# Dealing an expert's token slots over the partitions in runs of four instead of blocks of eight

## The chip, the cores and the metric

One core of one Trainium2 chip runs the whole layer as one program. The metric is device time in microseconds (us) of that core, the median of several executions.

## What is computed

A residual block on 512 tokens of width 1024: a projection, two token mixers (a gated linear recurrence and an attention over selected keys), an output projection and a LayerNorm, then a mixture of 64 experts and a second LayerNorm. The change lies in the mixture of experts:

```python
scores = jax.nn.sigmoid((t @ w_router).astype(jnp.float32))     # 512 x 64
...                                                            # 8 experts chosen for each token
def expert(acc, xs):
    wg, wu, wd, g = xs                                         # 1024x256, 1024x256, 256x1024, 512
    h = jax.nn.silu(t @ wg) * (t @ wu)
    return acc + g[:, None] * (h @ wd), None
routed, _ = lax.scan(expert, jnp.zeros_like(t), (w_e_gate, w_e_up, w_e_down, gates.T))
```

Each token goes to 8 of the 64 experts, so 4096 pairs of token and expert are worked on, 64 for an expert on average. Evaluated on the reference's inputs, an expert has between 41 and 84 tokens.

## The kernel before

**Stages.** Up to about 350 us the kernel does the mixers, the router and the first shared-expert work. Then eight *bodies* follow (`BODIES = 8`), and then a closing stage that adds up every token's eight rows and normalises.

**A body** handles 8 experts in six *rounds* (`ROUNDS = 6`). A round fills the 128 partitions with tokens: 96 slots (`CAP`, partitions 0 to 95) belong to one expert, its *own* expert, and 32 slots (`QUAD`, partitions 96 to 127) to a third of a fourth expert, the *tail*. Three rounds so serve four experts, and six rounds eight. No expert has over 96 tokens here, so eight bodies are the whole work.

**What a round does.** VectorE compares each token's place in its expert's list (`pos_x`, 0, 1, 2, ... in token order) with a constant for each slot, `slot_own` (L1290) or `slot_tail` (L1292). TensorE turns the match into a token number and a result row for each slot. GpSimd (L645) then gathers the tokens' rows of 4 KB from `h_rows` into `xg`, one per partition. A slot whose place is beyond the expert's last token gets an index out of bounds, and its row is skipped. TensorE transposes the rows (L1809), multiplies by gate and up weights (L1824, 64 matmuls), transposes the hidden values (L1724), and multiplies by the down weights (L1847, 32 matmuls). ScalarE and VectorE (L1324) copy the result to `y_sb`, and GpSimd (L661) scatters its rows of 4 KB to `y_rows` in HBM, again without the empty slots. So a body gathers about 512 rows and scatters as many.

**Weights.** SyncE's queue loads 3 MB for each expert: gate (L435), up (L436), down (L439), each as a tile of 128 partitions with 8 KB in each. There are three buffers for own experts and two for tails. A load is issued when its buffer's last reader is done (waits at L520 and after), so SyncE's queue holds several loads at any time. At the end of a half of three rounds an own and a tail buffer come free together.

**The end.** As result rows are complete, SyncE loads them from `y_rows` (L487, 20 loads, 16.8 MB in all). The last four loads wait for the last scatter. VectorE (L1370) and TensorE (L1921) add them, then the LayerNorm and the stores (L560, L563) follow.

**Slot order.** What the change touches is only which place of the list a partition takes: the constants `slot_own` and `slot_tail`, written once at the start by GpSimd (L602, L604).

Of the kernel before, what the change touches and what calls it, by code (L numbers as in the profile page):

```python
# [33 lines left out]
CAP = 96  # L34
MAXC = -(-SEQ // CAP)
RING = 7
QUAD = 32
# [7 lines left out]
def hybrid_block(nc, x, w_in, hg_lb_logits, hg_norm_g, q_norm_g, w_q_up, w_qidx_up, kv_norm_g, w_kv_up,  # L45
# [5 lines left out]
    with ExitStack() as ctx:  # L51
        def sb(name, shape, dt=F32):
            return ctx.enter_context(nc.sbuf_tensor(name, shape, dt))
# [19 lines left out]
        SLOT_AT = [(0, 4096), (EW, EW + 4096), (2 * EW, 2 * EW + 4096), (22528, 22528 + 4096), (18432, 31360)]  # L73
        w_gu = [at(g, 2, KD, DE) for g, _ in SLOT_AT]
        w_dn = [at(d, 2, DM) for _, d in SLOT_AT]

        w_lat = at(6144, KD, 452)
# [89 lines left out]
        slot_own = sb("slot_own", [P, CAP])  # L167
        slot_tail = sb("slot_tail", [P, 3, QUAD])
# [183 lines left out]
        def pe_unit(pe, name):  # L352

            n = number[name]
            if n >= RING:
                _, read_by, count = units[n - RING]
                pe.wait_ge(S[read_by], count)
            return ps[:, n % RING, :]
# [209 lines left out]
        def _(pool):  # L568
            link = linker(pool, "link_p")
            g = nc.gpsimd  # L570
# [21 lines left out]
                            pattern=[[-1, P]], channel_multiplier=1).then_inc(S["consts"], 1)  # L592
            for dst, src in small:
                pool.dma_start(dst, src, allow_slow_non_contiguous=True).then_inc(S["ld_small"], 16)
            g.affine_select(out=lower[:], in_=lower[:], compare_op=ALU.is_gt, fill=0.0, base=0,
                            pattern=[[1, P]], channel_multiplier=-1)
            g.affine_select(out=before[:], in_=before[:], compare_op=ALU.is_gt, fill=0.0, base=0,
                            pattern=[[1, NG], [-1, NG]], channel_multiplier=0)
            g.iota(dist[:], pattern=[[-1, SEQ]], base=SEQ - P, channel_multiplier=1,
                   allow_small_or_imprecise_dtypes=True)  # L600

            g.iota(slot_own[:].rearrange("p (b i) -> p b i", i=8), pattern=[[1, CAP // 8], [CAP // 8, 8]], base=0,  # L602
                   channel_multiplier=0, allow_small_or_imprecise_dtypes=True)
            g.iota(slot_tail[:].rearrange("p j (b i) -> p j b i", i=8), pattern=[[1, 3], [3, QUAD // 8], [CAP // 8, 8]],  # L604
                   base=0, channel_multiplier=0, allow_small_or_imprecise_dtypes=True)
            g.iota(tok_id[:], pattern=[[P, NT]], base=0, channel_multiplier=1, allow_small_or_imprecise_dtypes=True)
            g.memset(keep[:].rearrange("p (c s) -> p c s", s=CHUNK)[:, :, 0:1], 0.0).then_inc(S["consts"], 1)
# [13 lines left out]
            for h in range(HG):  # L621
# [3 lines left out]
                                     pattern=[[0, NT], [1, P]], channel_multiplier=-1))  # L625
# [1336 lines left out]
```

## Time and profile before

| | us |
|---|---|
| median of 3 runs | 1014.12 |
| lowest, highest | 1013.74, 1015.01 |
| the profiled execution, its own time | 1010.93 |
| span of that execution | 1009.2 |
| TensorE busy | 951.2 (94%) |
| VectorE, ScalarE, GpSimd busy | 371.2, 235.1, 134.4 |

All rows below come from the one profiled execution. Its own time is 1.7 us above its span and 3.2 us below the median. A busy TensorE is not by itself TensorE at its best: one reads the length of a repeated piece of work when nothing disturbs it, and compares it with the others. The share of the DMA engines is a mean over the 16 of them. A mean hides which of them is late, while a weight load has landed only when the slowest of the 16 has done its part.

### The profile page before, as it was taken

Reading aid. Unit: us, or ns where it says so; the run is one execution under the profiler, and the core shown is the slowest. Engines: PE = TensorE matmul, PEld = TensorE weight load, DVE = VectorE, ACT = ScalarE, POOL = GpSimd, SP = SyncE. Lnnn points to the kernel's source line nnn. Section 1 sums busy time; section 2 is a strip of 40 time slices with the busy share of each in tenths; the row PEclk is TensorE's granted clock in tenths of the full one; section 3 lists DMA queues with packets and bytes.
Section 4 is the critical chain, followed back from the end, with each engine's and each line's share of the span. In section 5 each row is a group of like instructions: output and inputs, shape, how many; then the busy total and the mean of one; then the engine's idle time right before and its main releaser. Section 6 shows DMA issues by size and latency. Waiting matters only on the chain.

```text
span 1009.2 us, 17383 instructions
## 1 busy us (share of the span) xinstructions
PE 951.2 (94%) x6758; PEld 422.8 (42%) x6758; DVE 371.2 (37%) x951; ACT 235.1 (23%) x470; POOL 134.4 (13%) x153
## 2 busy tenths in 40 slices
PE   7999999988999989999999998998998999998985
PEld 4444488753456533333333332333332433332332
DVE  1057895485363752222221111211211221110468
ACT  1224712353231111111211111211211221111112
POOL 3000321010000101111121110210210121110000
PEclk9999999989999989999999998999998999999998
DMA  8014123026003878999999999999999999999982
GB/s 296 1 42 168 54 72 125 1 84 260 1 1 139 327 287 322 405 384 412 400 392 411 386 395 371 383 392 386 388 398 371 382 395 416 397 394 417 368 358 121
DMA packets 60809, 285.15 MB, mean 283 GB/s; under 512 B 9920, under 2 KB 20416, under 8 KB 33888
## 3 DMA queue, kind: packets, MB, share of 16 engines
q1 hardware_dynamic: 46656, 250.90, 62.5%
q0 software_dynamic: 14112, 33.68, 8.7%
q8 instruction: 28, 0.46, 0.2%
q14 instruction: 13, 0.11, 0.0%
HBM read 271.96 MB, written 29.36 MB: 299 GB/s over the span
## 4 chain that ended last, share of the span: by engine, by line
PE 65%; DMA 21%; DVE 9%; issue 2%; ACT 1%; SPq 1%; DVEq 0%; POOLq 0%; ACTq 0%
PE ps L1824 25%; DMA arena<-in_w_e_up 15%; PE ps L1847 12%; PE ps L1675 6%; PE ps L1508 5%; PE ps L1593 4%; PE ps L1809 3%; DMA arena<-in_w_e_down 2%; DMA arena<-y_rows 2%; DVE arena L1028 2%; DVE top L1026 2%; DMA arena<-in_w_in 1%; PE ps L1645 1%; PE ps L1655 1%; PE ps L1921 1%
## 5 line engine op out<-in xcount | busy, mean ns | idle before, releaser
L1824 PE MATMUL ps<-arena 128*32 128x512 f32 x3072 | 350.6, 609 | 17.8 <-DMA arena<-in_w_e_up 16.7
L690 ACT ACTIVATE arena<-ps 128x512 f32<-128x512 f32 (+5 forms) x260 | 139.4, 575 | 291.7 <-PE ps L1847 148.5
L1824 PEld LDWEIGHTS ps<-arena 128*32 128x32 f32 x3072 | 96.1, 112 | 229.9 <-issue 210.0
L1847 PE MATMUL ps<-arena 128*32 128x512 f32 x1536 | 173.6, 592 | 0.9 <-DMA arena<-in_w_e_down 0.9
L1317 DVE SCALAR_TENSOR_TENSOR arena<-ps,slot_v,arena 128x256 f32<-128x256 f32 x48 | 23.2, 484 | 302.5 <-ACT arena L889 302.5
L661 POOL DMA_INDIRECT y_rows<-arena,idx_s x48 | 48.6, 1013 | 472.3 <-DVE arena L1324 472.3
L1847 PEld LDWEIGHTS ps<-arena 128*32 128x32 f32 x1536 | 49.6, 110 | 114.9 <-issue 114.9
L889 ACT ACTIVATE arena<-ps 128x256 f32<-128x256 f32 x48 | 18.4, 384 | 324.0 <-PE ps L1824 324.0
L1508 PE MATMUL ps<-arena 128*128 128x512 f32 x176 | 78.5, 603 | 2.9 <-DMA arena<-in_w_in 2.9
L1324 DVE COPY arena<-ps 128x512 f32<-128x512 f32 x48 | 33.2, 692 | 120.6 <-PE ps L1847 120.6
L1809 PEld LDWEIGHTS ps<-ident,arena 128*128 128x128 f32 x384 | 46.5, 194 | 42.4 <-issue 38.9
L1593 PE MATMUL ps<-arena 128*128 128x256 f32 x256 | 57.5, 381 | 2.0 <-ACT arena L729 1.9
L1809 PE MATMUL ps<-ident,arena 128*128 128x128 f32 x384 | 55.6, 288 | 3.8 <-DVE arena L1186 2.6
L1675 PE MATMUL ps<-arena 128*128 128x512 f32 x128 | 56.9, 598 | 0.4 <-issue 0.4
L1508 PEld LDWEIGHTS ps<-arena 128*128 128x128 f32 x176 | 33.8, 194 | 45.2 <-issue 45.2
L1593 PEld LDWEIGHTS ps<-arena 128*128 128x128 f32 x256 | 47.8, 190 | 9.7 <-issue 3.3
L645 POOL DMA_INDIRECT arena<-h_rows,idx_g x45 | 45.5, 1011 | 40.4 <-DVE idx_g L1307 26.8
L1675 PEld LDWEIGHTS ps<-arena 128*128 128x128 f32 x128 | 23.8, 191 | 29.1 <-issue 29.1
L1370 DVE TENSOR_TENSOR arena<-arena 128x1024 f32<-128x1024 f32 x22 | 26.9, 1223 | 17.0 <-DMA arena<-y_rows 16.6
L791 ACT ACTIVATE arena<-arena,nmax 128x128 f32<-128x128 f32 (+3 forms) x32 | 17.7, 554 | 49.4 <-DVE nmax L1103 49.4
L1026 DVE MAX8 top<-arena 128x8 f32<-128x256 f32 (+2 forms) x48 | 26.9, 560 | 1.4
L1290 DVE TENSOR_TENSOR arena<-slot_own,arena 128x384 bf16<-128x384 f32 x48 | 26.7, 557 | 1.0 <-issue 0.4
(268 smaller groups left out, 721.3 us busy)
## 6 DMA issues: line engine op xcount, KB each, us to landing
arena<-in_w_e_gate SPq DMA_DIRECT2D x64, 1024.0 KB, 10.0
arena<-in_w_e_up SPq DMA_DIRECT2D x64, 1024.0 KB, 22.2
arena<-in_w_e_down SPq DMA_DIRECT2D x64, 1024.0 KB, 21.8
arena<-y_rows SPq DMA_DIRECT2D x12, 1024.0 KB, 20.0
arena<-in_w_in SPq DMA_DIRECT2D x8, 1024.0 KB, 5.2
arena<-in_w_out SPq DMA_DIRECT2D x2, 2048.0 KB, 9.4
arena<-y_rows SPq DMA_DIRECT2D x8, 512.0 KB, 16.3
arena<-in_x SPq DMA_DIRECT2D x4, 512.0 KB, 5.2
```

Source lines behind the costliest of these rows:

```text
L645: pool.indirect_dma_start(out=xg[:, r % XBUF, :], out_offset=None, in_=h_rows, in_offset=bass.IndirectOffsetOnAxis(ap=idx_g[:, r:r + 1], a ...
L661: pool.indirect_dma_start(out=y_rows, out_offset=bass.IndirectOffsetOnAxis(ap=idx_s[:, r:r + 1], axis=0), in_=y_sb[:, r % XBUF, :], in_off ...
L690: return a.activation(o, i, ACT.Copy)
L1026: link(v.max(top8[:], cur[:, 0:n]))
L1324: v.tensor_copy(y_sb[:, r % XBUF, 512:1024], ps[:, 6, :]).then_inc(S["y_v"], 1)
L1370: ins = v.tensor_tensor(o, o, y_in[t, k][:, j], ALU.add)
L1508: last = m(o, w[:, k], xT[:, k], start=k == 0, stop=k == KD - 1)
L1593: last = m(o[:, 0:256], xT[:, k, t * P:(t + 1) * P], w_blk[b][:, k], start=k == 0, stop=k == KD - 1)
L1675: last = m(o, oT[:, k, t * P:(t + 1) * P], w_o[:, k, half * 512:(half + 1) * 512], start=k == 0, stop=k == KD - 1)
L1809: last = nc.tensor.transpose(ps[:, k // 4, (k % 4) * P:(k % 4 + 1) * P], xv[:, k], ident[:])
L1824: last = m(ps[c * QUAD:(c + 1) * QUAD, 2 + i2(r), :], xgT[:, i2(r), k * P + c * QUAD:k * P + (c + 1) * QUAD], w[:, :, k], start=k == 0, st ...
L1847: last = m(ps[c * QUAD:(c + 1) * QUAD, 5 + half, :], heT_x[:, i2(r), k * P + c * QUAD:k * P + (c + 1) * QUAD], w[:, k, half * 512:(half + ...
```

## The change

The places of the list are dealt over the partitions in another order. Before, partition 8b + i (b from 0 to 11, i from 0 to 7) of the own slots takes place b + 12i. After, the 96 own slots are 24 runs of four partitions, and the i-th partition of a run takes the run's number in the order of dealing plus 24i. The runs of partitions 0 to 31 come first in that order, those of 64 to 95 second, those of 32 to 63 third. The tail slots change alike, from 4 blocks of eight (j + 3b + 12i) to 8 runs of four (j + 3b + 24i). Both orders name every place once.

```diff
-            g.iota(slot_own[:].rearrange("p (b i) -> p b i", i=8), pattern=[[1, CAP // 8], [CAP // 8, 8]], base=0,
-                   channel_multiplier=0, allow_small_or_imprecise_dtypes=True)
-            g.iota(slot_tail[:].rearrange("p j (b i) -> p j b i", i=8), pattern=[[1, 3], [3, QUAD // 8], [CAP // 8, 8]],
+            for blocks, turn in ((0, 0), (1, 2), (2, 1)):
+                g.iota(slot_own[:, blocks * 32:(blocks + 1) * 32].rearrange("p (b i) -> p b i", i=4),
+                       pattern=[[1, 8], [24, 4]], base=8 * turn, channel_multiplier=0,
+                       allow_small_or_imprecise_dtypes=True)
+            g.iota(slot_tail[:].rearrange("p j (b i) -> p j b i", i=4), pattern=[[1, 3], [3, 8], [24, 4]],
                    base=0, channel_multiplier=0, allow_small_or_imprecise_dtypes=True)
```

What this does to a list of 64 tokens, the average, in the own slots:

| partitions | places before | filled before | places after | filled after |
|---|---|---|---|---|
| 0 to 3 | 0, 12, 24, 36 | 4 | 0, 24, 48, 72 | 3 |
| 4 to 7 | 48, 60, 72, 84 | 2 | 1, 25, 49, 73 | 3 |
| 8 to 11 | 1, 13, 25, 37 | 4 | 2, 26, 50, 74 | 3 |
| 12 to 15 | 49, 61, 73, 85 | 2 | 3, 27, 51, 75 | 3 |

On GpSimd, the only engine whose instructions change, the piece of the start where the constants are written stands so before (the names are tiles in on-chip memory):

```order
L597 AFFINE_SELECT before<-before 128x64
L599 IOTA dist 128x512
L602 IOTA slot_own 128x96
L604 IOTA slot_tail 128x96
L606 IOTA tok_id 128x4
L607 MEMSET keep 128x8
```

And so in the changed kernel:

```order
L597 AFFINE_SELECT before<-before 128x64
L599 IOTA dist 128x512
L604 IOTA slot_own 128x32 x3
L607 IOTA slot_tail 128x96
L609 IOTA tok_id 128x4
L610 MEMSET keep 128x8
```

Nothing moved but that three short writes of `slot_own` stand in the place of one; all that follows has its order, and line numbers that are 3 higher.

## Rows read from the trace of the kernel before

**Rows 1.** The page, the span in 40 equal slices.

```profile
PE   7999999988999989999999998998998999998985
DMA  8014123026003878999999999999999999999982
GB/s 296 1 42 168 54 72 125 1 84 260 1 1 139 327 287 322 405 384 412 400 392 411 386 395 371 383 392 386 388 398 371 382 395 416 397 394 417 368 358 121
```

**Rows 2.** The page, DMA queues: packets, MB, share of 16 engines' span.

```profile
q1 hardware_dynamic: 46656, 250.90, 62.5%
q0 software_dynamic: 14112, 33.68, 8.7%
```

**Rows 3.** Windows, six rounds each: length, busy times, granted clock, DMA share, GB/s.

```profile
396.96:468.38 71.42, 71.42 (x671) 26.63 (x673) 14.64 (x48) 13.97 (x25) 12.11 (x12) 1.00 0.99 399
468.38:540.50 72.12, 71.10 (x661) 26.28 (x661) 15.82 (x52) 14.69 (x26) 12.90 (x13) 1.00 0.99 400
540.50:616.20 75.70, 71.16 (x660) 26.34 (x660) 15.29 (x51) 13.68 (x24) 13.33 (x14) 0.99 0.99 398
616.20:692.72 76.52, 73.47 (x660) 26.57 (x660) 14.90 (x48) 13.68 (x24) 12.11 (x12) 0.97 0.96 383
692.72:768.73 76.01, 72.75 (x660) 26.39 (x660) 14.89 (x48) 13.68 (x24) 12.10 (x12) 0.97 0.97 387
768.73:843.75 75.02, 74.00 (x660) 26.63 (x661) 14.51 (x46) 13.68 (x24) 10.88 (x11) 0.96 0.96 387
843.75:918.60 74.85, 71.08 (x656) 26.17 (x656) 13.30 (x44) 13.68 (x24) 12.32 (x13) 1.00 0.99 401
```

**Rows 4.** Chain of waits in the second body: start, length (us), what.

```profile
397.28 7.00 PE ps L1824 x64
...
409.14 7.00 PE ps L1824 x64
...
468.38 1.83 PE ps L1824 x13
```

**Rows 5.** Chain of waits of the whole span, one stop in the loop.

```profile
588.64 27.52 DMA arena<-in_w_e_up
616.20 9.38 PE ps L1824 x64
```

**Rows 6.** Waits from 355 us on: total, times, longest (us).

```profile
PE ps L1824 <- DMA arena<-in_w_e_up: 16.7, 6, 4.5
PE ps L1847 <- DMA arena<-in_w_e_down: 0.9, 1, 0.9
```

**Rows 7.** Windows of 2 us inside one body.

```profile
584.00:586.00 2.00, 2.00 (x24) 0.52 (x16) 0.33 (x1) 0.00 (x0) 0.00 (x0) 1.00 1.03 428
586.00:588.00 2.00, 2.00 (x26) 1.48 (x22) 0.69 (x1) 0.91 (x2) 0.00 (x0) 1.00 0.87 291
588.00:590.00 2.00, 2.00 (x20) 0.57 (x24) 1.30 (x6) 0.98 (x2) 1.37 (x2) 1.00 0.79 291
```

**Rows 8.** Windows of the last body and the closing stage.

```profile
918.60:930.00 11.40, 11.40 (x96) 3.05 (x96) 0.48 (x1) 0.38 (x1) 0.00 (x0) 0.88 1.01 424
...
970.00:980.00 10.00, 5.41 (x15) 2.60 (x14) 6.13 (x6) 1.04 (x3) 0.00 (x0) 0.96 1.01 394
980.00:988.00 8.00, 5.94 (x12) 2.17 (x10) 4.75 (x6) 2.16 (x3) 0.00 (x0) 0.83 0.61 256
```

**Rows 9.** TensorE's timeline: its last wait for gate and up weights.

```profile
918.60 8.37 PE L1824 MATMUL ps<-arena 128*32 128x512 f32 x64 [3.78 <-DMA arena<-in_w_e_up]
```

**Rows 10.** Chain of waits of the whole span, its end.

```profile
960.52 8.60 DMA y_rows<-arena,idx_s
970.02 17.91 DMA arena<-y_rows
```

**Rows 11.** GpSimd's timeline and the tile `dist`: the constants and their first reader.

```profile
9.33 0.36 POOL L602 IOTA slot_own<- 128x96 f32 x1
...
L709 ACT ACTIVATE dist<-dist x1: 621/621/621, 50.3 to 50.3; 128x512 f32<-128x512 f32 x1
```

## The prediction, made before the changed kernel was run

> **What bounds the kernel now.** I read the slices of the page first [rows 1]. Until 350 us TensorE works and the DMA engines are mostly idle; from there to the end both rows read 8 or 9. So two things are near their limits in the stage that the change touches, and the question is which one ends last. The windows of six rounds [rows 3] tell it. The first two bodies shown take 71.42 and 72.12 us. The next five take 75.70, 76.52, 76.01, 75.02 and 74.85 us, 75.6 on average, with the same number of matmuls. The chain of waits gives TensorE's own pace: a round starts at 397.28 and the next at 409.14, six rounds later it is 468.38 [rows 4], so a body that waits for nothing takes 71.1 us. The loss comes in one stop per body: a load of up weights that took 27.52 us from issue to landing releases the gate and up matmuls, whose 64 then take 9.38 us instead of 7.00 [rows 4, 5], since the granted clock has dropped while TensorE stood still (0.96 or 0.97 over the bodies in the middle [rows 3]). There are 6 such waits with 16.7 us [rows 6]. So from the third body shown on the DMA engines set the pace, 4.5 us a body slower than TensorE.
>
> Are all 16 of them at their limit? In 918.60 to 930.00 the share is 1.01 and they move 424 GB/s [rows 8]; that is all of them busy, 26.5 GB/s each. The slow bodies run at 383 to 401 GB/s [rows 3], and once a body, just before the loads of an own and a tail expert are issued together, the rate falls to 291 GB/s with a share of 0.79 to 0.87 [rows 7]. Some engines have then run dry while others still work. So the work is dealt unevenly, or something else slows them.
>
> **Which engine has how much.** At 26.5 GB/s an 8 KB packet of weights takes 0.309 us and a 4 KB row 0.1545 us. A weight load has 128 such packets, 8 for each engine; a body has 24 loads, so 192 x 0.309 = 59.3 us for every engine. To this come 512 gathered and 512 scattered rows (8192 over eight bodies, 33.55 MB, which is GpSimd's queue of 33.68 MB but for its small loads at the start [rows 2]). Dealt evenly, an engine has 64 and the body takes 59.3 + 9.9 = 69.2 us, under TensorE's 71.1. Suppose instead that an engine serves runs of four partitions. Before, the first run of each block of eight holds places 0 to 47 of a list, full for nearly every expert, and the second run holds the rest. Eight engines then get 8 rows in each transfer, 48 in a body for gathers and 48 for scatters, and the other eight get 16 and 16 (512 - 8 x 48 = 128, over 8). The full ones need 59.3 + 96 x 0.1545 = 74.2 us, the others 64.2. The slow bodies take 75.6: the full engines explain it but for 1.4 us, and nothing at 69.2 does. Their mean rate, 7% under 424, and the dips fit eight engines that finish early.
>
> The Trainium skill, DMA: Bandwidth & Descriptors, section The descriptor swizzle, has for a 128-partition transfer of GpSimd that an engine writes two runs of four partitions, 32 apart, with partitions 64 to 127 on the second eight engines. The same page's section Specifications gives 8 partitions per engine as a convention, which read as blocks in a row would make the old order the even one. The body times side with the swizzle; the other reading is a rival below.
>
> **What the change does to it.** I dealt the lists of all 64 experts (counted by evaluating the reference's router on its inputs) in the new order to engines that serve runs r and r + 8 of each half of the partitions. The fullest engine then has 34 to 38 rows in each direction in a body and 282 over all eight bodies, where before it had 384. Per body that is on average 59.3 + 70.5 x 0.1545 = 70.2 us, and with the 1.4 us that the count missed before, 71.6.
>
> *In the loop.* TensorE needs 71.1, so the two are level and the DMA engines fall behind by 0.5 us a body, 4 us over eight. Before, they fell behind by 4.5 us a body, and the first real wait came after more than two bodies (72.12 still holds only about 1 us of it [rows 3]), so about 9 us of lag are covered by the loads in hand. 4 us stay inside that cover. So the waits go: the six bodies from 468.38 to 918.60 take 450.2 us and would take 6 x 71.1 = 426.6, a gain of 23.6. The last wait's slow matmuls (8.37 instead of 7.00 [rows 9]) give 1.4, the wait for the last down weights 0.9 [rows 6]. Together 25.9. What is late next is TensorE itself, whose rounds have no gap left. A few waits may stay, if single loads land late: 0 to 6 us; I take 1, since the counted lag stays within the cover.
>
> *In the closing stage.* The chain there is the last scatter, 8.60 us, and the loads of the result rows, 17.91 us [rows 10]. The engines are busy to the end of these loads: share 1.01 in 970 to 980, 0.61 in the last 8 us [rows 8]. The last four loads are 4 MB, 9.9 us at 424 GB/s, so some 8 us of the 17.91 are a queue ahead of them and latency. The fullest engine's total falls by 2 x (384 - 282) = 204 rows, 31.5 us. That is the most the whole kernel can gain; 25.9 of it is taken in the loop, which leaves 0 to 5.6 us here. I take 4, as the engines still have nearly no idle time in the loop and the lag they carry into this stage is mostly gone, though TensorE and VectorE have work of their own there.
>
> *What is added.* Two more instructions on GpSimd at 9.33 us. The one for 96 columns takes 0.36 us [rows 11]; three for 32 columns cost between nothing and 0.72 us more. The first reader of these constants' semaphore is ScalarE at 50.3 us [rows 11], 40 us later. That is the cover; it costs nothing. On VectorE, TensorE and SyncE no instruction changes, and the permuted slots alter no shape.
>
> Sum: 25.9 - 1 + 4 = 28.9 us, with ends of 25.9 - 6 + 0 = 20 and 31.5. The profiled execution would go from 1010.9 to 982. It was 3.2 us under the median; I let that difference stand: 1014.1 - 29 = 985 us, ends 982.6 and 994.
>
> **The rivals.**
>
> *A common ceiling.* Something shared by the 16 engines (HBM, or the work of feeding them) may bind at a rate under what the new loop wants. The seven windows [rows 3] moved 205.2 MB (each length by its rate); in 7 x 71.1 = 497.7 us that is 412 GB/s, and no body has yet gone over 401. If 401 is the ceiling, the bytes take 512 us instead of 521.6: 10 us gained, 1004. For it: two bodies with share 0.99 still moved only 399 and 400. Against it: 424 over 11.4 us [rows 8] and 428 in 584 to 586 [rows 7], and slices of 412, 416 and 417 [rows 1]. Ceilings between would give times between 985 and 1004.
>
> *The rows do not go by the partition.* If an indirect transfer hands its rows to the engines in another way (by turns over the rows that are there, say), the slots' order changes no engine's load. The time stays 1014. Against it: then the load was even before, 69.2 us, and the 75.6 has no cause.
>
> *The old order was the even one: slower.* If engine e serves partitions 8e to 8e + 7, the fullest engine had 281 rows in each direction over all bodies and would have 309 in the new order, since partitions 32 to 63 are dealt last and get fewer. That is 56 rows more, 8.7 us on the engine that decides wherever DMA sets the pace, so 1023. Against it: 59.3 + 70 x 0.1545 = 70.1 us a body before, which would not hold TensorE up; it decides only if each body's loads also lose 5 us in some other way. This is the reading that the Specifications of the same page would suggest.
>
> **How the numbers follow.** Forecast (even load, TensorE's pace) 0.80; a common ceiling 0.10; no effect 0.05; slower 0.05. The predicted time is 985. The forecast's own range is 982 to 994; to be held 8 times in 10 the range also takes in the milder ceilings: 981 to 1000. Within 0.2% (2 us, about what runs of this kernel can tell from no change) lies only the no-effect case: faster 0.90, same 0.05, slower 0.05.
>
> **What would show it.** Bodies of 71 to 72 us in the windows, with 408 to 415 GB/s and no dip to 291; no wait of L1827 (L1824 before) for up weights, or ones under 1 us; the granted clock at 1.00 through the loop; up loads that land clearly sooner than 27 us. In the closing stage a last scatter under 8 us and last loads near 14 us. Bodies of 73 to 75 us with an unbroken share of 0.99 would mean the ceiling; unchanged dips would mean that the dealing does not follow runs of four. The forecast is wrong as a whole if the fullest engine did not set those 75.6 us.

## The result, and the profile after

| us | before | after |
|---|---|---|
| median of 4 runs each | 1014.57 | 979.13 |
| lowest, highest | 1013.74, 1015.26 | 976.82, 981.55 |
| the profiled execution, its own time | 1010.93 | 979.53 |
| span of that execution | 1009.2 | 977.8 |

The ratio is 0.9656 (95% interval 0.9635 to 0.9676). The medians differ by 35.4 us, the two profiled executions by 31.4. The forecast was 985, with 981 as the low end of its range: right in direction, too small by 6 us in size, and outside the range by 2.

The page after, slices of the span, answers to [rows 1]:

```profile
PE   6999999988999989999999999999999999999996
PEclk9999999998999999999999999999999999999999
DMA  9014123025100869999999999999999999999993
GB/s 300 6 43 173 43 86 130 1 87 223 47 1 1 335 224 348 376 410 400 409 419 410 403 420 411 415 418 409 422 412 414 420 401 416 422 412 413 423 412 150
```

From the sixteenth to the thirty-ninth slice TensorE reads 9 throughout, and the rate of the DMA engines stays between 400 and 423 GB/s in the 22 slices from the eighteenth on. Before, it swung between 358 and 417 in the same slices. The windows of six rounds and of the closing stage after (length, busy times, granted clock, DMA share, GB/s), to be held against [rows 3]:

```profile
399.20:470.29 71.09, 71.09 (x664) 26.37 (x668) 14.66 (x48) 13.68 (x25) 12.10 (x12) 1.00 1.01 407
470.29:541.39 71.10, 71.10 (x665) 26.40 (x668) 14.90 (x48) 13.68 (x25) 12.11 (x12) 1.00 1.01 410
...
754.69:825.78 71.09, 71.09 (x664) 26.38 (x668) 14.90 (x48) 13.67 (x25) 12.10 (x12) 1.00 1.01 413
825.78:896.79 71.01, 71.01 (x661) 26.23 (x664) 14.22 (x47) 13.59 (x25) 12.11 (x12) 1.00 1.01 416
...
931.20:977.80 46.60, 36.30 (x117) 15.93 (x116) 40.10 (x55) 11.63 (x22) 2.40 (x2) 0.96 0.68 274
```

Every body takes TensorE's own 71.1 us, at a granted clock of 1.00. The whole stage from 350 us on has one wait for a DMA left in the list of waits, where [rows 6] had 17.6 us of TensorE's alone:

```profile
PEld ps L1924 <- DMA arena<-y_rows: 0.3, 1, 0.3
```

The median time from issue to landing of the up loads, in stretches of 71 us, is a meter of how far the DMA engines are behind. The kernel before, in 397 to 468, 468 to 539 and 539 to 610 us:

```profile
arena<-in_w_e_up SPq DMA_DIRECT2D x8, 1024.0 KB, 15.7
...
arena<-in_w_e_up SPq DMA_DIRECT2D x8, 1024.0 KB, 21.5
...
arena<-in_w_e_up SPq DMA_DIRECT2D x8, 1024.0 KB, 26.1
```

The changed kernel, in 468 to 539 and 823 to 894 us:

```profile
arena<-in_w_e_up SPq DMA_DIRECT2D x8, 1024.0 KB, 13.5
...
arena<-in_w_e_up SPq DMA_DIRECT2D x8, 1024.0 KB, 12.5
```

Before, the lag grows by some 5 us a body until TensorE is stopped. After, it does not grow.

For what follows, an execution is cut at two points of TensorE's timeline: the first gate and up matmul, and the start of the last down matmuls. In the changed kernel these are

```profile
362.22 8.77 PE L1827 MATMUL ps<-arena 128*32 128x512 f32 x64 [1.11 <-ACT arena L693]
...
931.13 3.64 PE L1850 MATMUL ps<-arena 128*32 128x512 f32 x32
```

and in the kernel before

```profile
359.20 9.88 PE L1824 MATMUL ps<-arena 128*32 128x512 f32 x64 [1.11 <-ACT arena L690]
...
955.28 3.64 PE L1847 MATMUL ps<-arena 128*32 128x512 f32 x32 [0.91 <-DMA arena<-in_w_e_down]
```

So the loop went from 596.1 to 568.9 us (27.2 gained), the closing stage from 53.9 to 46.7 (7.2 gained), and the start, which the change hardly touches, was 3.0 us longer in this execution. In the closing stage the last four loads of result rows, in 968 to 976 us before and in 943 to 950 us after, land sooner:

```profile
arena<-y_rows SPq DMA_DIRECT2D x4, 1024.0 KB, 16.9
...
arena<-y_rows SPq DMA_DIRECT2D x4, 1024.0 KB, 10.5
```

### The profile page after: what moved, and what is told of

Same layout as the page of the kernel before. It is cut to its first block, busy times and chain, and to the rows that moved or that the text cites. A ratio compares the mean times of both kernels' runs of the same rounds, so it can differ in the third digit from the quotient of the medians.

```text
span 977.8 us, 17385 instructions
## 1 busy us (share of the span) xinstructions
PE 941.8 (96%) x6758; PEld 421.8 (43%) x6758; DVE 371.0 (38%) x951; ACT 235.1 (24%) x470; POOL 135.0 (14%) x155
## 4 chain that ended last, share of the span: by engine, by line
PE 83%; DVE 13%; issue 1%; DMA 1%; ACT 1%; SPq 0%; DVEq 0%; ACTq 0%
PE ps L1827 35%; PE ps L1850 17%; PE ps L1678 6%; PE ps L1812 5%; PE ps L1511 5%; PE ps L1596 4%; DVE arena L1031 2%; DVE top L1029 2%; DVE arena L1373 2%; PE ps L1727 1%; DMA arena<-in_w_in 1%; PE ps L1658 1%; PE ps L1648 1%; PE ps L1668 1%; PE ps L1521 1%
## 5 line engine op out<-in xcount | busy, mean ns | idle before, releaser
L1827 PE MATMUL ps<-arena 128*32 128x512 f32 x3072 | 341.5, 596 | 1.1 <-ACT arena L693 1.1
L1850 PE MATMUL ps<-arena 128*32 128x512 f32 x1536 | 173.6, 592 | 0.0
L1511 PE MATMUL ps<-arena 128*128 128x512 f32 x176 | 78.7, 605 | 2.5 <-DMA arena<-in_w_in 2.5
L1812 PE MATMUL ps<-ident,arena 128*128 128x128 f32 x384 | 55.7, 288 | 3.8 <-DVE arena L1189 2.6
L1678 PE MATMUL ps<-arena 128*128 128x512 f32 x128 | 58.8, 615 | 0.4 <-issue 0.4
L1106 DVE CUSTOM_DVE_ANT_0 arena<-ps,arena 128x128 f32<-128x128 f32 (+3 forms) x32 | 14.4, 488 | 36.6 <-PE ps L1658 35.6
## 6 DMA issues: line engine op xcount, KB each, us to landing
arena<-y_rows SPq DMA_DIRECT2D x12, 1024.0 KB, 13.5
```

The source lines that it names most:

```text
L1511: last = m(o, w[:, k], xT[:, k], start=k == 0, stop=k == KD - 1)
L1678: last = m(o, oT[:, k, t * P:(t + 1) * P], w_o[:, k, half * 512:(half + 1) * 512], start=k == 0, stop=k == KD - 1)
L1812: last = nc.tensor.transpose(ps[:, k // 4, (k % 4) * P:(k % 4 + 1) * P], xv[:, k], ident[:])
L1827: last = m(ps[c * QUAD:(c + 1) * QUAD, 2 + i2(r), :], xgT[:, i2(r), k * P + c * QUAD:k * P + (c + 1) * QUAD], w[:, :, k], start=k == 0, st ...
L1850: last = m(ps[c * QUAD:(c + 1) * QUAD, 5 + half, :], heT_x[:, i2(r), k * P + c * QUAD:k * P + (c + 1) * QUAD], w[:, k, half * 512:(half + ...
```

## The experiments

The table has all profiled executions, cut in the same way. *Rows* is the number of rows that the fullest engine has in each direction over all bodies, counted from the inputs for engines that serve two runs of four partitions 32 apart. *Lost* is loop and closing stage together, above the changed kernel's 615.6 us. The last column is 0.309 us (two rows of 0.1545) for each row above 282; it so takes the new order's fullest engine as just level with TensorE. Loop, closing stage and lost are from one execution each. The ratios below are against executions of the kernel before made beside each run, whose medians were 1012.2 to 1012.9 us.

| kernel | rows | median us | start | loop | closing | lost | by count |
|---|---|---|---|---|---|---|---|
| after | 282 | 979.13 | 362.2 | 568.9 | 46.7 | 0 | 0 |
| flip_pairs | 281 | 978.29 | 359.5 | 569.8 | 46.8 | 1.0 | 0 |
| natural_turn | 294 | 981.96 | 360.8 | 569.8 | 48.6 | 2.7 | 3.7 |
| old_order_early | 304 | 978.47 | 358.6 | 569.8 | 46.8 | 1.0 | 6.8 |
| dose_third | 317 | 988.37 | 362.4 | 569.6 | 55.7 | 9.7 | 10.8 |
| half_dose | 332 | 991.77 | 359.1 | 577.2 | 54.2 | 15.8 | 15.5 |
| dose_two_thirds | 354 | 999.31 | 362.5 | 582.8 | 53.4 | 20.6 | 22.2 |
| old_order_late | 360 | 1007.94 | 360.8 | 590.1 | 55.9 | 30.3 | 24.1 |
| dose_five_sixths | 370 | 1003.63 | 356.3 | 589.8 | 53.6 | 27.7 | 27.2 |
| before | 384 | 1014.57 | 359.2 | 596.1 | 53.9 | 34.4 | 31.5 |
| same_again | 384 | 1013.19 | 360.1 | 597.0 | 55.2 | 36.6 | 31.5 |
| flip_upper_half | 384 | 1014.39 | 356.7 | 597.3 | 55.9 | 37.6 | 31.5 |

### The kernel before once more (same_again)

No edit.

> The kernel before, unchanged, profiled once more. It serves to learn how much one profiled execution differs from another ahead of the experts. The profile of before had its first gate and up matmul at 359.20 us and that of the changed kernel at 362.22 us, though nothing ahead of it was changed. Theory 1: these 3.0 us are scatter between executions (the clock granted in the mixers), so this profile may have its first gate and up matmul anywhere from 359 to 363 us, and the time is 1014 to 1015 us. Rival: the two extra constant writes or the new slot order cost these 3 us; then this profile starts the experts at 359 us again. The loop itself should have 6 waits for up weights and bodies of 75 to 76.5 us.

1013.19 us, ratio 1.0013 (0.9989 to 1.0037). Its start is 360.1 us, and over all twelve profiles the start lies between 356.3 and 362.5 us in no relation to the slot order: flip_upper_half, with one more constant write than before, has 356.7. The 3.0 us were scatter, as theory 1 had it. Single executions of this run went from 1010.6 to 1016.7 us, and those of the same kernel beside the other runs down to 1005.8, so one profiled execution says where time goes, and only the medians say how much of it is gone to within a few us.

### Which runs share an engine (flip_pairs)

```diff
-            g.iota(slot_own[:].rearrange("p (b i) -> p b i", i=8), pattern=[[1, CAP // 8], [CAP // 8, 8]], base=0, ...)
-            g.iota(slot_tail[:].rearrange("p j (b i) -> p j b i", i=8), pattern=[[1, 3], [3, QUAD // 8], [CAP // 8, 8]], ...)
+            for b0 in (0, 8):
+                g.iota(slot_own[:, 8 * b0:8 * b0 + 32].rearrange("p (b i) -> p b i", i=8),
+                       pattern=[[1, 4], [12, 8]], base=b0, ...)
+            for h in range(2):
+                g.iota(slot_own[:, 32:64].rearrange("p (b h i) -> p b h i", h=2, i=4)[:, :, h],
+                       pattern=[[1, 4], [12, 4]], base=4 + 48 * (1 - h), ...)
+            for h in range(2):
+                g.iota(slot_tail[:].rearrange("p j (b h i) -> p j b h i", h=2, i=4)[:, :, :, h],
+                       pattern=[[1, 3], [3, 4], [12, 4]], base=48 * (1 - h), ...)
```

> Blocks of eight partitions as before, with the same places in each block as before; only inside the blocks of partitions 32 to 63 and 96 to 127 the two runs of four change places, so that there the second run is the full one. If an engine serves the two runs of four that lie 32 partitions apart (the theory), its full run is now paired with a sparse one: fullest engine 281 rows in each direction over all bodies instead of 384, bodies of 71.1 us, and a time of 979 us (977 to 983), as the changed kernel. If an engine serves runs that lie 64 apart, full runs stay with full ones (fullest 384) and the time stays 1014. If an engine serves a block of eight, nothing changes for any engine and the time stays 1014. If the new order is faster for another reason than the engines' load (order of addresses in memory, for instance), 1014 as well, or something between.

978.29 us, ratio 0.9675 (0.9641 to 0.9709): the whole gain, with blocks of eight that hold exactly what they held before. Two windows of this kernel:

```profile
540.00:611.00 71.00, 71.00 (x664) 26.33 (x660) 14.80 (x49) 13.58 (x25) 12.02 (x13) 1.00 1.01 414
611.00:682.00 71.00, 71.00 (x664) 26.35 (x660) 14.82 (x48) 13.57 (x25) 12.03 (x12) 1.00 1.01 416
```

That ends three rivals. An engine does not serve a block of eight, nor runs 64 apart, and the new order's own pattern (24 runs, turns) is not needed. What counts is that the two runs of four that lie 32 partitions apart hold a full one and a sparse one together. It is the pairing that the Trainium skill gives in DMA: Bandwidth & Descriptors, section The descriptor swizzle, for a 128-partition transfer of 1 MiB; here it holds for indirect gathers and scatters that skip their empty slots.

### Half of the unevenness taken away (flip_upper_half)

```diff
-            g.iota(slot_tail[:].rearrange("p j (b i) -> p j b i", i=8), pattern=[[1, 3], [3, QUAD // 8], [CAP // 8, 8]], ...)
+            for h in range(2):
+                g.iota(slot_tail[:].rearrange("p j (b h i) -> p j b h i", h=2, i=4)[:, :, :, h],
+                       pattern=[[1, 3], [3, 4], [12, 4]], base=48 * (1 - h), ...)
```

> The kernel before with the two runs of four changing places in the tail's partitions 96 to 127 alone. By the theory the eight engines of partitions 64 to 127 are then even (220 to 259 rows in each direction), while of the eight of partitions 0 to 63 four still have 378 to 384. Theory: a load has landed when its slowest engine is done, so the time stays within 2 us of before, 1012 to 1015, though half of the unevenness is gone. Rival, the mean or the number of idle engines counts (a common limit that profits from every engine kept busy): half of the gain, 997 us.

1014.39 us, ratio 1.0022 (0.9996 to 1.0048). Eight engines are even now and four are still full, and nothing is gained. The waits for weights are nearly as before (total, times, longest), 16.1 us where [rows 6] had 16.7:

```profile
PE ps L1826 <- DMA arena<-in_w_e_up: 16.1, 5, 3.7
```

The fullest engine decides, not the mean over the sixteen. With the one before it this is the core of the case: the same swap of two runs is worth nothing in one half of the partitions and everything in both.

### How much a row costs (half_dose, dose_third, dose_two_thirds, dose_five_sixths)

All four are the changed kernel with a second pair of constants in the old order, from which VectorE takes those of the rounds named. For half_dose:

```diff
+        own_old = keep[:, 256:352]
+        tail_old = keep[:, 352:448].rearrange("p (j i) -> p j i", j=3)
...
             def placed(i, r, e0, early=False):
+                old = r < 3
+                own_c, tail_c = (own_old, tail_old) if old else (slot_own[:], slot_tail[:])
```

In the others the condition is `r % 3 == 0` (a third), `r % 3 != 0` (two thirds) and `r != 0` (five sixths).

> The changed kernel, but the rounds 0 to 2 of every body keep the old order and only rounds 3 to 5 have the new one. The fullest engine then has 332 rows in each direction, between 282 and 384: 42 a body, 59.3 + 84 x 0.1545 + 1.4 = 73.7 us by the count. Theory: the lag grows by 2.6 us a body, 20 us over eight, of which about 9 are covered; the loop loses 11 to 12 us against the changed kernel and the closing stage up to 7: 990 to 998 us. Rival, a threshold (any engine below TensorE's pace or not, no dependence on the size): 979 or 1014. Rival, proportional to the rows of the fullest engine without a cover: 979 + 35 x 50/102 = 996.

> The changed kernel with the old order in rounds 0 and 3 of each body: the fullest engine has 317 rows in each direction. By the prediction's own count (a row 0.1545 us, 1.4 us a body beside, 9 us covered) the loop loses 8 x (59.3 + 1.4 - 71.1) + 2 x 317 x 0.1545 - 9 = 5.8 us. By the line through the two measured points (384 rows: 27.1 us lost against 569.0; 332 rows: 8.2 us) a row costs 0.18 us, and the loss here is 2.7 us. The closing stage is between the changed kernel's 46.6 us and the 54 of before. Time 982 to 991 us.

> The changed kernel with the old order in rounds 1, 2, 4 and 5 of each body: the fullest engine has 354 rows in each direction. By the prediction's count the loop loses 17.2 us against 569.0, by the line through the two measured points 16.2 us; closing stage 54 us as before. Time 1001 to 1005 us. Rival, the loss follows the rounds in the old order and not the fullest engine (two thirds of 27.1): 18 us, which only together with dose_third (one third: 9 us) is told from the others.

> The changed kernel with the old order in all rounds of a body but round 0: the fullest engine has 370 rows in each direction, and no body is in the old order as a whole. At 0.309 us for each: 27 us more than the changed kernel's 615.6 us from the first gate and up matmul to the end. At 0.338 us: 30 us. If the surplus of before belongs to the rows of the fullest engine alone, this run lies near the line between dose_two_thirds (354 rows, 20.6 us) and before (384 rows, 34.4 to 36.6 us), 28 to 29 us; if it belongs to whole bodies in the old order, near 27.

991.77, 988.37, 999.31 and 1003.63 us. There is no threshold: the loss goes up with the fullest engine's rows, and all four lie within 1.6 us of 0.309 us a row (9.7, 15.8, 20.6 and 27.7 against 10.8, 15.5, 22.2 and 27.2). The medians say the same less sharply, 9.2, 12.6, 20.2 and 24.5 us above the changed kernel's, the last from two executions only. But the place of the loss moves. In dose_third the loop loses 0.7 us (569.6), as much as its one wait, 0.8 us for the last down weights, while the up loads land later in every body; here 397 to 468, 610 to 681 and 823 to 894 us:

```profile
arena<-in_w_e_up SPq DMA_DIRECT2D x9, 1024.0 KB, 12.1
...
arena<-in_w_e_up SPq DMA_DIRECT2D x8, 1024.0 KB, 16.5
...
arena<-in_w_e_up SPq DMA_DIRECT2D x8, 1024.0 KB, 20.3
```

The lag of about 8 us that has gathered by then comes out in the closing stage (55.7 instead of 46.7 us), where VectorE and TensorE wait for the result rows:

```profile
DVE arena L1381 <- DMA arena<-y_rows: 16.8, 6, 7.4
...
PE ps L1933 <- DMA arena<-y_rows: 3.8, 1, 3.8
```

In half_dose the loop has 3 waits for up weights as well:

```profile
DVE arena L1381 <- DMA arena<-y_rows: 18.0, 5, 8.1
...
PE ps L1836 <- DMA arena<-in_w_e_up: 4.5, 3, 2.4
```

So the cover of about 9 us that the prediction spoke of is real, but here it is a loan: what it hides in the loop falls due at the end. My expectations had the loop lose more than it did: 5.8 or 2.7 us for the third (measured 0.7), 11 to 12 for the half (8.3), 16 to 17 for two thirds (13.9, and a median of 999.31 us under the 1001 to 1005 expected).

### Dealt in the natural order (natural_turn)

```diff
-            for blocks, turn in ((0, 0), (1, 2), (2, 1)):
+            for blocks, turn in ((0, 0), (1, 1), (2, 2)):
```

> The changed kernel, but the three blocks of 32 partitions are dealt in their natural order (0 to 31, 32 to 63, 64 to 95) instead of first, third, second. The fullest engine then has 294 rows in each direction, not 282, since partitions 0 to 63 belong to the same eight engines and get the remainders twice. Theory of the count: the lag over eight bodies grows by 12 x 2 x 0.1545 = 3.7 us against the changed kernel and stays inside the cover of about 9 us: no wait for weights in the loop, which stays at 569 us from the first gate and up matmul to the last down matmuls; 979 us, at most 2 more from the closing stage. Rival, there is no room left in the changed kernel (its DMA engines are just level with TensorE): the loop grows by up to 3.7 us and waits for up weights come back.

981.96 us, ratio 0.9714 (0.9671 to 0.9756). The loop takes 569.8 us, as in flip_pairs, without a wait. But the up loads land later and later, after 11.5 us in 397 to 468 us and after 15.2 in 823 to 894, so 12 rows more on the fullest engine are enough to make it fall behind. The closing stage is 1.9 us longer and waits for result rows again:

```profile
DVE arena L1373 <- DMA arena<-y_rows: 3.8, 2, 2.0
...
PE ps L1924 <- DMA arena<-y_rows: 2.1, 1, 2.1
```

The order of the three blocks is worth 2.7 us by the profiles and 2.8 by the medians, which can hardly tell so little; the growing lag and the waits can.

### The old order in the first rounds, and in the last (old_order_early, old_order_late)

```diff
+                old = isinstance(i, int)
+                own_c, tail_c = (own_old, tail_old) if old else (slot_own[:], slot_tail[:])
```

The first ten rounds are those written out with a plain number `i`. For old_order_late the condition is turned round.

> The changed kernel with the old order in the first ten rounds (one body and four rounds), the new order in the other 38. Theory of the cover: the fullest engines fall behind by 4.5 x 10/6 = 7.5 us in these rounds, which the loads in hand cover, so the loop has no wait for weights, keeps its 569 us and the time is 979 to 983 us; what lag is left shows in the closing stage alone. Rival, each round in the old order costs its 0.75 us wherever it stands: 7.5 us lost in the loop, 986.5 us.

> The changed kernel with the new order in the first ten rounds and the old one in the other 38: the complement of old_order_early. The fullest engine has 360 rows in each direction. Loop and closing stage together (from the first gate and up matmul to the end) took 615.6 us in the changed kernel. Theory of the fullest engine at 0.309 us for each place in each direction (two rows of 0.1545): 78 x 0.309 = 24 us more. If a row costs more than its bytes (0.169 us, so 0.338 for the two): 26 us. If the surplus of before over the count (34.4 to 36.6 us lost for 102 rows, 3 to 5 us above 0.309 each) comes from whole bodies in the old order, four fifths of it show here too: 27 to 28 us. Rival, loss by the number of rounds in the old order wherever they are: 38/48 of 35 = 28 us, but then old_order_early should have lost 7 us and lost none. Up loads should need about 13 us to land in the first body and climb by about 5 us a body after it.

With the old order early: 978.47 us, ratio 0.9688 (0.9638 to 0.9738), no wait in the loop, and a closing stage as short as the changed kernel's, although a lag was built up. The up loads of this kernel in 397 to 468, 468 to 539 and 823 to 894 us:

```profile
arena<-in_w_e_up SPq DMA_DIRECT2D x8, 1024.0 KB, 14.8
...
arena<-in_w_e_up SPq DMA_DIRECT2D x8, 1024.0 KB, 16.7
...
arena<-in_w_e_up SPq DMA_DIRECT2D x7, 1024.0 KB, 15.0
```

Once the new order holds the lag does not grow, it shrinks by 0.3 us a body. So the DMA engines are level with TensorE in the new order, or a little faster, which one execution can't tell apart (in flip_pairs the same medians go up and down between 12.1 and 13.9 us). The prediction had them 0.5 us a body slower. Two things here are not explained: the ten rounds leave a lag some 3 us above the changed kernel's (16.7 against 13.5 us), where I had expected 7.5, and 2.5 us of it are still there in the last of the three stretches without making the closing stage longer.

With the old order late: 1007.94 us, ratio 0.9952 (0.9912 to 0.9992), 30.3 us lost, more than any figure I had put on it (24 to 28), which is 4.8 us for each of its 6.3 bodies in the old order, as before has 34.4 to 36.6 over 8 (4.3 to 4.6). Its up loads in the first four stretches of 71 us from 397 us on:

```profile
arena<-in_w_e_up SPq DMA_DIRECT2D x8, 1024.0 KB, 12.3
...
arena<-in_w_e_up SPq DMA_DIRECT2D x8, 1024.0 KB, 16.3
...
arena<-in_w_e_up SPq DMA_DIRECT2D x8, 1024.0 KB, 20.4
...
arena<-in_w_e_up SPq DMA_DIRECT2D x8, 1024.0 KB, 25.5
```

It loses more than dose_five_sixths, though its fullest engine has 10 rows less. One reason can be argued, though no run isolates it: what the DMA engines could do ahead in the first ten rounds is not saved up, as TensorE sets the pace there, so only the bodies of the old order count. With old_order_early, which lost 1.0 us where the total of rows gives 6.8, this speaks for reckoning with the lag per body and not with the total.

## Why the prediction missed

**What bounds the kernel: right.** The fullest DMA engines set the pace from the third body on. flip_upper_half shows that it is the fullest, flip_pairs which runs share one. The rival of a common ceiling is gone: the bodies run at 407 to 416 GB/s where 401 had been its mark. The two rivals in which the order of slots does nothing, or the old one was the even one, fell with the 35 us and with flip_pairs.

**The loop: right in kind, near in size.** Predicted were 25.9 less 1 us, measured 27.2; none of the allowed waits stayed. About 1 us of the difference is the very first round (9.88 against 8.77 us for its 64 matmuls), which scatters like the start: flip_pairs and old_order_early have loops of 569.8.

**The step that failed** is the carry of "the 1.4 us that the count missed before", whole, into the new order, by which its fullest engine would need 71.6 us a body and fall behind by 0.5. It does not fall behind: the up loads land after 13.5 us in the second body and after 12.5 in the last, and in old_order_early a lag even shrinks.

The count's other figure, 70.2 us without the 1.4, is too low, though. It would leave 0.9 us a body free, so that the fullest engine could take about 305 rows before anything is lost, and dose_third with its 317 would lose some 3.6 us. It lost 9.7, and natural_turn falls behind with 294. The packets in the traces tell what is missing. A 4 KB row of GpSimd's queue has a median of 0.159 us, not 0.1545; an 8 KB packet of weights has 0.309, as counted; and each transfer has one more packet for each engine, of 4 bytes and 0.009 us. GpSimd's queue has 5776 such packets, as many as its 96 gathers and scatters have closing packets (1536) and empty slots (4096), and 144 others. An estimate from these lengths, with 24 loads, 6 gathers and 6 scatters a body and 25.5 empty slots: the fullest engine needs 59.3 + 70.5 x 0.159 + (36 + 25.5) x 0.009 = 71.1 us a body in the new order, TensorE's own pace. So about 0.9 of the 1.4 us does carry over, and the 0.5 does not. It stays an estimate, since it goes by medians: the weight packets of the six bodies from 470 us on have a mean of 0.317 us, and a share of 1.01 says that some packets' times overlap.

**What hung on it.** First the closing stage, sized at 4 us and at most 5.6. It gained 7.2. The lag of some 9 us that before carried into it is gone: the last loads, put near 14 us, landed after 10.5, the last wait for result rows is 0.3 us, and VectorE's additions now lead the chain. Second "the most the whole kernel can gain", 31.5 us, as 204 rows of 0.1545 us. Loop and closing stage gained 34.4, and against same_again 36.6. The prediction's own number, 4.5 us of lag a body over eight bodies, is 36 us, and I should have set it against the 31.5: if the new order has no lag, the gain is the whole lag of the old one.

**The profile and the median.** The profiled execution of before was 3.2 to 3.6 us under its median, and I carried that difference over as fixed. That of the changed kernel was 0.4 us above its own, after a start that was 3.0 us longer. That accounts for 4 us between the 31.4 us of the profiles and the 35.4 of the medians. The low end, 981, lay only 1.6 us under the bound of the sum, 982.6, which is too little room for it; starts that differ by 6 us between executions ask for 2 or 3 us on either side.

**The chances** of 0.90 for faster and 0.80 for this mechanism stood on the right side. **The constant writes** on GpSimd cost nothing that can be seen, as predicted.

**A reading that was a little off.** The mean rate of the five slow bodies is 391 GB/s, 8% under 424 and not 7%; nothing hangs on it.

**What stays open** is the rest of the 1.4 us. By the packets a full engine needs 59.3 + 96 x 0.159 + 36 x 0.009 = 74.9 us a body in the old order, and the slow bodies took 75.6. With 0.318 us for two rows the doses lie within 2.3 us of the count, while the kernel before lies 2 to 4 us above it and flip_upper_half and old_order_late 5.2 and 5.5. The mean of the weight packets, 0.325 us in the slow bodies before against 0.317 after, is a hint and not a cause. Whole bodies in the old order seem to cost more than the full engines' packets, and mixed bodies do not; as two executions of one kernel differ by 2 us here, this is weak for before alone. No run here shows why.

## What to carry to other kernels

Here a transfer was done only when its fullest DMA engine was done (four full engines left, nothing gained), so for rows that are only partly there, count them by engine and not by mean: runs of four partitions, with the runs 32 apart on one engine, were what to spread over here. A lag that buffers hide in a loop and that grows to its end is paid in the stage behind it (9 us in dose_third), so set the gain at the whole lag per body times the bodies, up to the next engine's pace. And a part of a measured time that a count doesn't explain must not be carried to the changed kernel as if it were fixed: look first for what it is, as here in the lengths of single packets, and keep both ends for the rest in the range.

## What was unexpected of the hardware

- The DMA engines moved 407 to 416 GB/s over each body of 71 us, beside a TensorE that was busy throughout, with up loads landing after 13 us instead of 22 to 26.
- Easing four of the eight full engines gained nothing: 1014.39 us in flip_upper_half, against 1013.19 to 1014.57 for the kernel before.
- The start, up to the first gate and up matmul and but for constant writes the same in all kernels here, took from 356.3 to 362.5 us in twelve executions.
- A row packet of 4 KB took 0.159 us where half of an 8 KB packet's 0.309 is 0.1545, and the number of 4-byte packets of 0.009 us is that of the closing packets and the empty slots together: a skipped row seems to leave one behind.
